# Reciprocals of attention's sums as exponential of a negative logarithm on ScalarE

**Trace summary.** How to read it: one execution, slowest core, us unless ns; L and a number is a source line. 1 busy time by engine, 2 the same in 40 slices (tenths; PEclk the granted TensorE clock), 3 DMA queues, 4 the chain that set the end, 5 groups by cost and what they waited for, 6 DMA issues and landing times.

```text
span 1827.7 us, 28618 instructions; the slowest of 8 cores (1818.7 to 1827.7 us)
## 1 busy us (share of the span) xinstructions
PE 1608.2 (88%) x8389; PEld 701.0 (38%) x8544; DVE 944.3 (52%) x1243; ACT 1439.0 (79%) x1796; POOL 350.6 (19%) x450
## 2 busy tenths in 40 slices
PE   2689988888888599999889999989999989999995
PEld 0264333333333234443334444334443344444442
DVE  4536687787775653222454322263322296555546
ACT  3338767767756499999789999879999978889983
POOL 2013344443447410000021000011100011100000
PEclk9779999999999799999999999999999999999997
DMA  9630332232220621211012111121111202433223
GB/s 215 176 115 11 137 120 82 90 131 77 89 73 25 155 82 53 64 53 64 24 64 70 53 64 53 36 64 64 58 64 47 64 13 81 140 109 116 93 104 138
DMA packets 40036, 152.11 MB, mean 83 GB/s; under 512 B 5200, under 2 KB 5840, under 8 KB 36432
## 3 DMA queue, kind: packets, MB, share of 16 engines
q1 hardware_dynamic: 38880, 142.80, 23.4%
q0 software_dynamic: 1008, 7.47, 2.5%
HBM read 104.77 MB, written 52.95 MB: 86 GB/s over the span
## 4 chain that ended last, share of the span: by engine, by line
PE 65%; DVE 11%; ACT 8%; issue 7%; DMA 6%; POOL 2%; SPq 1%; DVEq 0%; another core or an unknown queue 0%; ACTq 0%; POOLq 0%
PE psx L842 22%; PE psx L865 21%; PE psx L708 9%; ACT pt L991 7%; PE psx L825 5%; DMA xt<-xt 2%; DMA tab_spill<-sin 1%; DVE rc L1232 1%; PE psx L723 1%; PE psx L733 1%; PE psx L753 1%; DMA tabo<-tab_spill 1%; DMA g_spill<-sg 1%; PE psx L764 1%; PE psx L790 1%
## 5 line engine op out<-in xcount | busy, mean ns | idle before, releaser
L991 ACT ACTIVATE pt<-psx 128x1024 bf16<-128x1024 f32 (+3 forms) x1152 | 1052.1, 951 | 123.0 <-PE psx L842 92.7
L842 PE MATMUL psx<-qr,kt 128*128 128x512 bf16 (+3 forms) x2261 | 638.6, 362 | 44.0 <-ACT pt L991 26.6
L865 PE MATMUL psx<-pt,vp 128*128 128x512 bf16 (+3 forms) x2253 | 646.5, 362 | 16.6 <-POOL pt L1347 11.9
L865 PEld LDWEIGHTS psx<-pt,vp 128*128 128x128 bf16 x2304 | 224.7, 98 | 283.2 <-issue 47.2
L842 PEld LDWEIGHTS psx<-qr,kt 128*128 128x128 bf16 x2304 | 191.4, 97 | 335.1 <-issue 240.0
L1347 POOL TENSOR_TENSOR pt<-pt,tri 128x128 bf16<-128x128 bf16 x256 | 116.9, 460 | 1056.5 <-ACT pt L991 1050.3
L1186 DVE TENSOR_TENSOR rr<-psx,xo 128x512 f32<-128x512 f32 x128 | 88.0, 690 | 282.0 <-PE psx L825 280.4
L1327 POOL TENSOR_TENSOR ps<-px,eb 128x512 bf16<-128x512 f32 x128 | 170.9, 1353 | 209.4 <-ACT px L960 202.1
L825 PE MATMUL psx<-wo,g 128*128 128x512 bf16 x501 | 188.3, 385 | 10.7 <-DVE g L1212 5.1
L708 PE MATMUL psx<-ho,w3g 128*128 128x512 bf16 x492 | 121.8, 388 | 7.1 <-DVE t L1066 3.0
L1174 DVE CAST vp<-psx 128x512 bf16<-128x512 f32 x62 | 42.8, 691 | 150.5 <-PE psx L814 150.0
(11 more groups left out here) (121 smaller groups left out, 1433.7 us busy)
## 6 DMA issues: line engine op xcount, KB each, us to landing
xt<-xt SPq DMA_DIRECT2D x15, 2048.0 KB, 10.0
xo<-x_own SPq DMA_DIRECT2D x32, 512.0 KB, 4.6
r_spill<-rr SPq DMA_DIRECT2D x32, 512.0 KB, 2.9
xo<-r_spill SPq DMA_DIRECT2D x32, 512.0 KB, 3.6
out<-ob SPq DMA_DIRECT2D x32, 512.0 KB, 2.7
q_spill<-qst SPq DMA_DIRECT2D x32, 256.0 KB, 2.7
g_spill<-sg SPq DMA_DIRECT2D x8, 1024.0 KB, 3.9
qr<-q_spill SPq DMA_DIRECT2D x32, 256.0 KB, 3.5
```

The lines of the kernel that those rows point to most:

```text
L842: m = e.matmul(PSX[k % 2][:, t * 512:t * 512 + 512 - c0], lhsT=KT[hh][:, kb * 128:(kb + 1) * 128], rhs=QR[m_ % 4][:, hh, c0:512], start=Tr ...
L865: m = e.matmul(acc[:, c0:512], lhsT=VP[:, kb, hh:hh + 2, :], rhs=PT[k % 3][:, t, 0:512 - c0], start=(s == 0 and n == 0), stop=(s == 4 * j ...
L991: e.activation(out=PT[k % 3][:, :, 0:w], in_=PSX[k % 2][:].rearrange("p (a b) -> p a b", a=2)[:, :, 0:w], func=AF.Exp).then_inc(s_exp, 1)
```

**Old kernel.**

| what | value |
|---|---|
| time, median of 3 runs | 1829.4 us (1829.37 to 1830.61) |
| the profiled execution's own time | 1829.22 us |
| span of its slowest core (core 2) | 1827.7 us |
| spans of all cores | 1818.7 to 1827.7 us |
| TensorE matmul busy | 1608.2 us (88%) |
| ScalarE busy | 1439.0 us (79%) |
| VectorE busy | 944.3 us (52%) |
| GpSimd busy | 350.6 us (19%) |
| chain of waits, by engine | TensorE 65%, VectorE 11%, ScalarE 8%, issue 7%, DMA 6% |

**Computes.**

```python
h = rmsnorm(x, norm_gain)
q_lat, kv_lat, k_rope, q_s, k_s, v_s, gate = split(h @ w_in)
o_a = mla_group(q_lat, kv_lat, k_rope, ...)  # causal: softmax(q k^T * scale) v
o_b = swa_group(q_s, k_s, v_s, ...)          # window of 128, bias and sinks
y = concatenate([o_a, o_b]) * silu(gate)
out = rmsnorm(x + y @ w_out, final_norm)
```

**Change tried.** For each chunk ScalarE replaces the sums in RC by their natural logarithm and then by the exponential of its negative. For 31 chunks both passes cover 512 columns and are issued behind the exponential of the third slot after the chunk's last; for the last chunk they run in two halves of 256 columns. VectorE keeps the multiplication, which moves to the start of the fourth slot after the chunk's last. The semaphore that counted two steps for each half counts one, and two new ones count logarithms and reciprocals.

```diff
@@ -406,7 +406,9 @@
         s_msk = sem("probs_masked")
         s_pv = sem("pv_done")
         s_af = sem("accumulator_read")
-        s_yn = sem("y_norm_step")
+        s_yl = sem("acc_sum_ln_made")
+        s_yr = sem("acc_sum_reciprocal_made")
+        s_yn = sem("y_half_divided")
         s_ff = {b: sem("filler_in_bank%d" % b) for b in (0, 1, 2, 3, 6, 7)}
         s_fr = {b: sem("filler_bank%d_read" % b) for b in (0, 1, 2, 3, 6, 7)}
         s_gy = sem("mla_y_gated")
@@ -462,6 +464,11 @@
         masked_before = [0]
         for k in range(NS):
             masked_before.append(masked_before[-1] + (1 if slot_blocks(k)[1] else 0))
+
+        def last_of_chunk(k):
+
+            p, j, hh, s = slots[k]
+            return hh == 1 and s == 4 * j + 3
 
         fill = {k: [] for k in range(-1, NS + 1)}
         for c in range(NSL):
@@ -970,6 +977,13 @@
                     e.activation(out=EB[:, t, :, q0:q0 + 32].rearrange("p h q -> p q h"), in_=bank_of(*en)[:, 0:256].rearrange("p (q h) -> p q h", h=8),
                                  func=AF.Exp).then_inc(free_sem(*en), 1)
 
+            def sum_reciprocal(m, cl, n=0):
+
+                q.wait_ge(s_af, 2 * m + 2)
+                e.activation(out=RC[:, cl], in_=RC[:, cl], func=AF.Ln).then_inc(s_yl, 1)
+                q.wait_ge(s_yl, m + 1 + n)
+                e.activation(out=RC[:, cl], in_=RC[:, cl], func=AF.Exp, scale=-1.0).then_inc(s_yr, 1)
+
             def out_norm(m):
 
                 r = m % 2
@@ -989,8 +1003,12 @@
                 if k >= 3:
                     q.wait_ge(s_pv, k - 2)
                 e.activation(out=PT[k % 3][:, :, 0:w], in_=PSX[k % 2][:].rearrange("p (a b) -> p a b", a=2)[:, :, 0:w], func=AF.Exp).then_inc(s_exp, 1)
+                if k >= 3 and last_of_chunk(k - 3):
+                    sum_reciprocal(NSL * slots[k - 3][0] + slots[k - 3][1], slice(0, 512))
                 for b in on_at.get(k, []):
                     out_norm(b)
+            for n in range(2):
+                sum_reciprocal(4 * NSL - 1, slice(256 * n, 256 * n + 256), n)
             for b in on_at.get(NS, []):
                 out_norm(b)
             for i in range(2):
@@ -1206,9 +1224,9 @@
                 g = NSL + j
                 q.wait_ge(s_gl[g % 4], 16 * (g // 4 + 1))
                 if pairs.stop == 4:
-                    q.wait_ge(s_yn, 4 * (NSL * 3 + j) + c1 // 128)
+                    q.wait_ge(s_yn, 2 * (NSL * 3 + j) + c1 // 256)
                 else:
-                    q.wait_ge(s_yn, 4 * (NSL * 2 + j) + 4)
+                    q.wait_ge(s_yn, 2 * (NSL * 2 + j) + 2)
                 e.tensor_tensor(out=G[g % 4][:, pairs, c0:c1], in0=G[g % 4][:, pairs, c0:c1], in1=YT[:, pairs, j * 512 + c0:j * 512 + c1],
                                 op=ALU.mult).then_inc(s_gy, 1)
 
@@ -1220,7 +1238,7 @@
                 vr = slice(64 * hh, 64 * hh + 64)
                 sr = slice(64 - 64 * hh, 128 - 64 * hh)
                 q.wait_ge(s_pv, k + 1)
-                q.wait_ge(s_yn, 4 * (a // 2))
+                q.wait_ge(s_yn, 2 * (a // 2))
                 e.tensor_copy(out=RC[vr, :], in_=acc[sr, :])
                 e.tensor_copy(out=YA[vr, :], in_=acc[vr, :]).then_inc(s_af, 1)
 
@@ -1229,14 +1247,16 @@
                 p, j = m // NSL, m % NSL
                 cl = slice(256 * n, 256 * n + 256)
                 q.wait_ge(s_af, 2 * m + 2)
-                e.reciprocal(out=RC[:, cl], in_=RC[:, cl]).then_inc(s_yn, 1)
-                q.wait_ge(s_yn, 4 * m + 2 * n + 1)
+                q.wait_ge(s_yr, m + 1 if m < 4 * NSL - 1 else m + 1 + n)
                 e.tensor_tensor(out=YT[:, p, j * 512 + 256 * n:j * 512 + 256 * n + 256], in0=YA[:, cl], in1=RC[:, cl], op=ALU.mult).then_inc(s_yn, 1)
 
             for k in range(NS):
                 p, j, hh, s = slots[k]
                 if k == 16:
                     wait_q_stored(q, 4 * NSL)
+                if k >= 4 and last_of_chunk(k - 4):
+                    for n in range(2):
+                        norm_half(NSL * slots[k - 4][0] + slots[k - 4][1], n)
                 if k in gy_at:
                     gate_y(gy_at[k], slice(0, 4) if gy_at[k] < NSL - 1 else slice(0, 3), 0, 512)
                 if s == 4 * j + 3:
@@ -1245,9 +1265,6 @@
                     read_filler(en)
                 for b in ob_at.get(k, []):
                     out_block(b)
-                for n in range(2):
-                    if k >= n + 1 and slots[k - n - 1][2] == 1 and slots[k - n - 1][3] == 4 * slots[k - n - 1][1] + 3:
-                        norm_half(NSL * slots[k - n - 1][0] + slots[k - n - 1][1], n)
             for n in range(2):
                 norm_half(4 * NSL - 1, n)
                 gate_y(NSL - 1, slice(3, 4), 256 * n, 256 * n + 256)
```

**After the run.** The edit cost 1.2% of the run time.

The kernel became slower: 1.0124 times the time before, 95% interval 1.0104 to 1.0143. On the 1829.55 us that the kernel before takes (median of 4 runs) that is 1852 us; three runs of the change took 1850.85, 1851.9 and 1854.4 us. Two others, of 1888.4 and 2015.86 us, ran with the cores of one die at a lower granted clock and are left out of the comparison. The profiled execution took 1854.4 us, its slowest core spans 1852.9 us.

A forecast was written before the change was run, and what follows sets the result against it. The prediction took attention to be bound by ScalarE, with TensorE running close beside it and little room in either. Its terms, 37 - 9 - 12 - 3, gave 13 us slower, 1842 us, between 1826 and 1858 us.

The forecast's parts named there:

- ScalarE pays 37 us, 9 of them absorbed: Attention: two added passes cost 1.2 us a chunk, 37 us over 31 chunks; 0.3 us a chunk, 9 us, is absorbed.
- The side that would have made it not slower: Chunk starts: TensorE sets the pace, 30 of 37 us absorbed, VectorE's relief counts fully; 1821 us; faster by over 0.2%: 0.13.
- The upper case, 1858 us: Attention: the logarithm waits on ScalarE for VectorE's late copy of the sums, nothing absorbed; about 1858 us; no separate chance.
- VectorE gives back 12 us in attention: Attention: reciprocals no longer delay filler-bank reads that stall TensorE; largest wait 11.6 us, with smaller ones about 12 us back.
- The tail gives back 3 us: Tail: two 1.75 us reciprocals leave VectorE's chain for half-width passes on a free ScalarE; about 3 us less.

**Why the prediction was right, and which terms were off.**

The forecast was 13 us slower, 1842 us, between 1826 and 1858 us; the kernel took 1852 us, 1.24% slower (1.04 to 1.43%). Direction and mechanism were right, the size was short by some 10 us: the passes cost about 3.5 us more than forecast, VectorE's relief was about 3.7 us less and came from other waits than the one it was read from, and the tail gave 0.7 us less.

The main cause: attention gained two ScalarE passes a chunk, in a stream that has no room for them. With the passes added to the kernel before as idle work, its reciprocals in place, the time rose by 29.8 us. In the other direction, with the passes taken out of the changed kernel, the time was 11.2 us below the kernel before. The sum of both, 18.6 us, agrees with the change's 22.7 us within the intervals (each some 3 us either way). That it is a little smaller is no surprise: the added passes leave out the last chunk's, in the tail, where the changed kernel takes 1.1 us longer with passes than without (28.9 and 27.8 us).

The terms, one by one:

- *ScalarE pays 37 us, 9 of them absorbed.* The step held. A pass takes 0.62 to 0.63 us where 0.59 was taken from another pass of its size, and 1.25 us a pair. Attention is 31.5 us longer with the passes than without them in the changed kernel, and 28.3 us longer in the kernel before, against 28 forecast. It is 1.0 us a chunk; the pair lengthens ScalarE's own stream by 1.25 us at its place and by 1.07 us over three slots, so about 0.2 us a chunk is absorbed where 0.3 was allowed. The trace of the kernel before could have given the nearer price: its first stage makes 32 such pairs, a logarithm and an exponential of 512 columns in place, for another tile (count | busy, mean ns | idle before):

```profile
L966 ACT ACTIVATE rcs<-rcs 128x512 f32<-128x512 f32 x32 | 20.1, 630 | 2.9
L964 ACT ACTIVATE rcs<-rcs 128x512 f32<-128x512 f32 x32 | 20.1, 628 | 44.7 <-DVE rcs L1145 44.7
```

The 2.9 us before the exponentials are 0.09 us each, so by an estimate from these rows a pair takes 1.35 us, less the 0.1 us by which the next pass overlaps its end: the 1.25 us that the pair then took.

- *The side that would have made it not slower: that the passes fall into ScalarE's waits for scores.* ScalarE's waits fell only from 92.7 to 86.7 us, while TensorE's waits for ScalarE rose from 26.6 to 56.0 us. The passes are nearly free only in the first chunks of the second, third and fourth pair of heads (-0.13, 0.34 and 0.07 us with the passes added to the kernel before), where ScalarE has waits to fill.
- *The upper case, 1858 us: a logarithm that waits for VectorE's copy of the sums, with nothing absorbed.* The logarithms in the stream waited 1.5 us in all. Nothing absorbed alone, 37 - 12 - 3, would have been 22 us, 1851 us; the prediction doesn't work out the rest up to 1858 us.
- *VectorE gives back 12 us in attention, from TensorE's waits on filler banks.* A filler bank holds a product of key or value building or of the output projection until VectorE has read it. This step read the wrong row. The wait that it was taken from, 11.6 us behind VectorE's copies of keys, is 11.3 us after the change: it lies far from any reciprocal, where one bank is filled and emptied in turn. The relief was real but smaller, 8.3 us with the passes taken out, and came from the smaller waits, which fell from 10.1 to 2.6 us on the slowest core. Most of them lay in three chunks: in each, a reciprocal of 1.75 us stood before work that TensorE needed from VectorE, a read of an output-projection bank (1.34 us of waiting), copies of keys and values (2.10 and 2.62 us) and a gate product (2.25 us). That 12 us lies near 8.3 is in part luck. A total of waits on an engine doesn't say which of its instructions made them late.
- *The tail gives back 3 us.* Measured 2.3 us (31.2 to 28.9, mean of the cores). On the slowest core VectorE's chain got 2.3 us shorter, and a load that had been early enough now ended last for 1.13 us.

By the traces the sum is 31.5 - 8.3 - 2.3 = 20.9 us. The rest up to 22.7 us is within the interval.

That VectorE now waits for ScalarE (38.9 us of idle time) looks like a new cost and isn't one: without any such wait the passes alone cost 29.8 us. Neither is it a burst that the two score buffers fail to bridge. With the exponential one slot, that is one attention pass, after the logarithm in 21 chunks the kernel took about 1844 us, and these chunks were shorter by 0.27 us in the mean, about as ScalarE's stream was (0.3 us); the rest of their growth stayed (0.73 of 0.99 us).

The Trainium skill, "ScalarE: Activation LUTs", section "What ACT_TABLE_LOAD costs", gives 186 ns + 0.833 ns a column for a pass with immediate scale and bias, by estimate 612 ns for 512 columns. The trace agrees within 3%: 623 and 629 ns. The same page of the Trainium skill, section "Table sets: the hidden batching unit", says that one table set holds both exponential and logarithm. The trace agrees here too: the slowest core's two table loads, of 1.28 us each, lie at 10.3 and 30.7 us, and none in attention.

Open: why, away from the chunks named above, single chunks grow by as little as 0.16 or as much as 2.37 us. No run was made on it; fillers stand differently in each chunk. The relief alone was timed with the multiplications moved as in the change, so what the move by itself does is not shown.

**What to carry to other kernels.**

Before moving work off an engine that is half idle, look at which waits its instructions really end: here 112 us of VectorE's time were worth about 11 us, while 1.25 us a chunk put into a full stream cost 1.0 us in the mean. Two engines that are both nearly full behave like one chain: most of what was put into one showed as waits of the other (29.4 us more for 38.8 us of passes), and the idle time shown before the first was mostly not at the place of the insertion. If dependent passes must go into a full stream, put another piece of work between them.

**What the runs showed of the hardware.**

In this kernel a ScalarE pass that needed the result of the pass just before it cost more than its duration. Logarithm and exponential of 512 columns side by side took 1.25 us of the stream (0.62 us, 0.09 us of waiting, and 0.54 us to the start of the next pass); with an independent pass between them each took 0.52 us, since the next pass started about 0.10 us before one had ended. The 0.21 us between the two, and 0.09 us in the third slot from the logarithm (0.99 us long side by side, 0.90 us apart), make the 0.30 us a chunk that the separated form saved.
